# Decoder layer with block-sparse and forgetting attention on eight cores: squares before value copies, forget products a group later, rotary tables for two heads, and the last stage's loads and last tile in another order

**Profiler page.** How to read it: one execution, slowest core, us unless ns; L and a number is a source line. 1 busy time by engine, 2 the same in 40 slices (tenths; PEclk the granted TensorE clock), 3 DMA queues, 4 the chain that set the end, 5 groups by cost and what they waited for, 6 DMA issues and landing times.

```text
span 3017.4 us, 65434 instructions; the slowest of 8 cores (2982.8 to 3017.4 us)
## 1 busy us (share of the span) xinstructions
PE 2879.4 (95%) x19508; PEld 1627.6 (54%) x19508; DVE 1643.8 (54%) x3402; ACT 1397.8 (46%) x2614; POOL 454.4 (15%) x557
## 2 busy tenths in 40 slices
PE   5888999999999999999999999999999899899997
PEld 2344444445666666666566656665666455444443
DVE  5535434142777767776886776577574144333332
ACT  3333220103777767777566655565566200134343
POOL 0000002130000010000121111112111133122222
PEclk9899999999999999999999999999999999999998
DMA  7354537464454434434455465466556577722322
GB/s 208 147 143 124 138 79 195 123 181 98 86 98 89 99 75 91 92 67 88 85 130 123 107 124 133 104 137 132 127 121 132 175 211 213 259 74 74 111 74 75
DMA packets 213779, 372.87 MB, mean 124 GB/s; under 512 B 44320, under 2 KB 159136, under 8 KB 205216
## 3 DMA queue, kind: packets, MB, share of 16 engines
q1 hardware_dynamic: 159696, 261.52, 28.8%
q0 software_dynamic: 24560, 93.43, 18.6%
q10 hardware_dynamic: 29184, 13.63, 1.6%
HBM read 391.04 MB, written 97.12 MB: 162 GB/s over the span
## 4 chain that ended last, share of the span: by engine, by line
PE 86%; DMA 5%; DVE 4%; issue 2%; ACT 1%; POOL 1%; ACTq 0%; SPq 0%; DVEq 0%; POOLq 0%
PE ps L1302 34%; PE ps L1299 13%; PE ps L1349 10%; PE ps L1327 9%; PE ps L1400 6%; PE ps L1449 6%; PE ps L1409 5%; DVE arena L1720 1%; DMA arena<-MK_s 1%; DMA bigb<-c_big 1%; DMA arena<-PG_s 1%; DMA arena<-TB_s 1%; PE ps L1457 1%; DVE arena L1706 1%; PE ps L1263 0%
## 5 line engine op out<-in xcount | busy, mean ns | idle before, releaser
L1302 PE MATMUL ps<-arena 128*128 128x384 bf16 (+1 forms) x6400 | 1432.1, 348 | 10.8 <-ACT arena L1551 5.6
L1302 PEld LDWEIGHTS ps<-arena 128*128 128x128 bf16 x6400 | 626.1, 99 | 427.8 <-issue 39.5
L1582 ACT ACTIVATE arena<-arena 128x384 bf16<-128x384 f32 (+3 forms) x880 | 533.1, 620 | 227.0 <-DVE arena L1799 192.3
L1349 PEld LDWEIGHTS ps<-arena 128*128 128x128 bf16 x5408 | 441.9, 98 | 313.8 <-issue 42.0
L1349 PE MATMUL ps<-arena 128*128 128x129 bf16 x5408 | 596.2, 221 | 15.2 <-DVE arena L1819 9.6
L1586 ACT ACTIVATE arena<-ps 128x384 bf16<-128x384 f32 (+3 forms) x880 | 438.2, 498 | 326.3 <-PE ps L1327 324.6
L1327 PE MATMUL ps<-arena 128*128 128x384 bf16 (+3 forms) x1760 | 581.7, 331 | 5.9 <-DVE arena L1799 5.7
L1799 DVE TENSOR_TENSOR arena<-ps,arena 128x384 f32<-128x384 f32 (+3 forms) x880 | 489.4, 565 | 164.3 <-PE ps L1327 153.4
L1299 PE MATMUL ps<-arena 128*128 128x512 bf16 x2048 | 499.5, 385 | 12.5 <-DVE arena L1720 9.9
L1819 DVE TENSOR_TENSOR arena<-arena 128x384 bf16<-128x384 bf16 (+2 forms) x832 | 343.3, 426 | 201.9 <-ACT arena L1586 189.3
L1299 PEld LDWEIGHTS ps<-arena 128*128 128x128 bf16 x2048 | 201.5, 99 | 221.3 <-issue 34.1
(11 more groups left out here) (115 smaller groups left out, 1734.1 us busy)
## 6 DMA issues: line engine op xcount, KB each, us to landing
arena<-w_main POOLq DMA_DIRECT2D x96, 512.0 KB, 6.2
arena<-MK_s SPq DMA_DIRECT2D x80, 384.0 KB, 5.8
arena<-V_s SPq DMA_DIRECT2D x16, 1032.0 KB, 5.5
arena<-w_v POOLq DMA_DIRECT2D x32, 512.0 KB, 10.4
arena<-x_T SPq DMA_DIRECT2D x16, 1024.0 KB, 8.3
arena<-TB_s SPq DMA_DIRECT2D x32, 512.0 KB, 4.8
arena<-SG_s SPq DMA_DIRECT2D x16, 832.0 KB, 7.1
arena<-x_tok SPq DMA_DIRECT2D x13, 1024.0 KB, 5.1
```

The source lines that it names most:

```text
L1302: ins = e.matmul(pk[:, 0:w], lhsT=B.wk[P.wk[gk, a] % 3][:, c, :], rhs=B.hT[t][:, c, :], start=(c == 0), stop=(c == NCH - 1))
L1349: ins = e.matmul(ps[b][:, col:col + 129], lhsT=B.PT[n % 6][:, j * 128:(j + 1) * 128], rhs=B.V[par][:, kt, :], start=(kt == 0 and j == j0), ...
L1582: e.activation(out=B.PT[n % 6][:, c_lo:w], in_=B.Sp[n % 3][:, c_lo:w], func=AF.Exp, bias=B.ccol[:, i, kt:kt + 1], scale=1.0).then_inc(a_P, 1)
```

**Old kernel.**

| what | value |
| --- | --- |
| three timed runs | 3020.28 us median (3019.37 to 3204.72) |
| the profiled execution | 3019.57 us; span of core 7, 3017.4 us |
| odd cores, span | 3015.4 to 3017.4 us |
| even cores, span | 2982.8 to 2985.7 us |
| TensorE busy, core 7 | 2879.4 us (95%) |
| VectorE, ScalarE, GpSimd busy | 54%, 46%, 15% |
| share of TensorE in the chain that ended last | 86% |
| the two f32 transposes of a chunk (L1429), start to start of what follows | 0.21 us |
| last gate product's end, first of the last chunk's start | 2979.13, 2984.15 us |
| last sigmoid starts, final multiplication starts and lasts | 3001.23, 3007.42, 2.35 us |

**Computes.**

```python
h = rmsnorm(x, g_norm)                       # (4, 4096, 2048)
qa, ka, va, za, qb, kb, vb, fb, zb, ga, gb = split(h @ w_in)
oa = moba_attention(rope(qa), rope(ka), va)  # 8 heads of 128, top 3 past blocks of 256 keys + own
logf = log_sigmoid(fb + b_f)
ob = fox_attention(qb, kb, vb, logf)         # 8 heads, logits + sum of logf, causal
ya = (oa * silu(za)) @ w_branch_a
yb = (ob * silu(zb)) @ w_branch_b
mixed = sigmoid(ga) * ya + sigmoid(gb) * yb
x = x + mixed @ w_out
pg = sigmoid(rmsnorm(x, g_ple) @ w_ple_gate)
x = x + (p @ w_ple_up) * pg                  # p: 256 wide
out = rmsnorm(x, g_final)
```

**Patch.** In the first phase all four squares of a tile stand ahead of the value groups, and a forget product stands one group later (on the odd cores' second part, at five groups behind its normalisation). The odd cores take context heads 8 to 15 in pairs, so that one rotary table serves two groups. The computation of the rotary angles is put down in three pieces. The loads of the branch weights, of the gated values (GT) and of the sigmoid gates are issued between the last gate blocks. The gate weights of the last stage come in four blocks of columns, not of rows. The embeddings `p` are transposed on the host and converted in GpSimd's load, so that their transposes and a copy fall away. The last chunk is turned into other banks and another buffer ahead of the fourth gate product of the chunk before; its last addition is on VectorE and its final multiplication and store are in four pieces on two queues. The first forget product waits for its own weights alone.

```diff
@@ load_wk
-        while self.wk_next < len(self.wk_list):
+        total = len(self.wk_list)
+        while self.wk_next < total + 3:
...
-            self.items.append(("LW", x))
+            self.items.append(("LW", x) if x < total else ("LB", x - total))
@@ plan (rotary tables)
-        for i in range(8, 16):
+        for i in (range(8, 16, 2) if odd else range(8, 16)):
             for t in (ctx if odd else own):
-                for g in ([("Kc", i, t, 0)] if odd else [("K", i, t, 0), ("Q", i, t, 0)]):
+                for g in ([("Kc", i, t, 0), ("Kc", i + 1, t, 0)] if odd else [("K", i, t, 0), ("Q", i, t, 0)]):
@@ plan (behind the windows)
+        self.group(late[1])
         add(("END",))
-        for g in late[1:]:
+        for k, g in enumerate(late[2:]):
+            if k < 4:
+                add(("GL", k))
             self.group(g)
@@ before_odd (the same order for even cores in plan)
         for t in self.ctx[1:-1]:
             for j in range(4):
+                add(("XS", t + 2, j))
+            for j in range(4):
                 self.group(("V", 0, t, j))
-                add(("XS", t + 2, j))
             self.normal(t + 2)
-            self.forget(t)
             for i in range(3):
-                self.group(("Kc", i, t, 0))
                 for q in ((0, 1), (2,), (3,))[i]:
                     add(("LX", t + 3, q))
+                self.group(("Kc", i, t, 0))
+                if i == 0:
+                    self.forget(t)
...
         for k, x in enumerate(range(6, 10)):
+            n = 8 * k + 4 if k else 2
             for q in range(4):
-                at.setdefault(8 * k + q, []).append(("XS", x, q))
+                if k:
+                    at.setdefault(8 * k, []).append(("XS", x, q))
                 if x < 9:
-                    at.setdefault(8 * k + 6, []).append(("LX", x + 1, q))
-            at.setdefault(8 * k + 5, []).append(("XN", x))
-            at.setdefault(8 * k + 7, []).append(("F", NORM[x][0]))
+                    at.setdefault(n + 1, []).append(("LX", x + 1, q))
+            at.setdefault(n, []).append(("XN", x))
+            at.setdefault(n + 5, []).append(("F", NORM[x][0]))
...
-        for i in range(8, 12):
+        for pair in (8, 10, 12, 14):
             for t in self.ctx:
-                self.group(("Kc", i, t, 0))
-        for t in self.ctx:
-            for j in range(TILES[t][1]):
-                self.group(("V", 3, t, j))
-        for i in range(12, 16):
-            for t in self.ctx:
-                self.group(("Kc", i, t, 0))
+                self.group(("Kc", pair, t, 0))
+                self.group(("Kc", pair + 1, t, 0))
+            if pair == 10:
+                for t in self.ctx:
+                    for j in range(TILES[t][1]):
+                        self.group(("V", 3, t, j))
@@ sync_program
+            elif kind == "LB":
+                n = it[1]
+                x = len(P.wk_list) + n
+                if n == 0:
+                    e.wait_ge(d_cast, 16 * 66)
+                e.wait_ge(pe_g, P.wk_end[x - 3])
+                e.dma_start(out=wabr[x % 3], in_=WAB_s[n]).then_inc(d_wab[x % 3], 16)
...
-        e.dma_start(out=PGr[:, 0:4, :], in_=PG_s[0:4].rearrange("c p t -> p c t")).then_inc(d_pg[0], 16)
-        e.dma_start(out=upr, in_=UP_s.rearrange("c p t -> p c t")).then_inc(d_tail, 16)
-        for c4 in range(1, 4):
-            e.dma_start(out=PGr[:, 4 * c4:4 * c4 + 4, :],
-                        in_=PG_s[4 * c4:4 * c4 + 4].rearrange("c p t -> p c t")).then_inc(d_pg[c4], 16)
+        for b in range(4):
+            e.dma_start(out=PGr[:, :, b * 512:(b + 1) * 512],
+                        in_=PG_s[:, :, b * 512:(b + 1) * 512].rearrange("c p t -> p c t")).then_inc(d_pg[b], 16)
+            if b == 0:
+                e.dma_start(out=upr, in_=UP_s.rearrange("c p t -> p c t")).then_inc(d_tail, 16)
@@ tensor_program
-            for c in range(2):
-                ins = e.transpose(out=ps[6][:, c * 128:(c + 1) * 128], in_=pin[t % 2][:, c * 128:(c + 1) * 128], identity=ident32[:])
-            ins.then_inc(pe_h2T, 1)
...
+            lhs = mxt[no % 2] if t == no - 1 else h2T
             for b in range(4):
+                s = 4 * t + b
+                if t == no - 2 and b == 3:
+                    turn(no - 1)
@@ scalar_program
-            elif kind == "END":
-                e.wait_ge(pe_PV, len(P.steps))
-                stores_done(e, d_gt, len(P.qtiles))
-                for c in range(16):
-                    e.dma_start(out=B.GTr[:, c, :], in_=GT_s[:, c, 0:P.no * 128]).then_inc(d_gtl[c], 16)
+            elif kind == "GL":
+                k = it[1]
+                if k == 0:
+                    e.wait_ge(pe_PV, len(P.steps))
+                    stores_done(e, d_gt, len(P.qtiles))
+                e.dma_start(out=B.GTr[:, 4 * k:4 * k + 4, :], in_=GT_s[:, 4 * k:4 * k + 4, 0:P.no * 128]).then_inc(d_gtl[k], 16)
@@ gpsimd program
+        def embeddings(t):
+            if t >= 2:
+                e.wait_ge(pe_pg, 8 * (t - 1))
+            e.dma_start(out=pT[t % 2], in_=p_T[P.c0 + t]).then_inc(d_pin[t % 2], 16)
```

More of the change, by code:

```diff
@@ L355, in plan @@
         self.tab_next = 0
-        for i in range(8, 16):
+        for i in (range(8, 16, 2) if odd else range(8, 16)):
             for t in (ctx if odd else own):
-                for g in ([("Kc", i, t, 0)] if odd else [("K", i, t, 0), ("Q", i, t, 0)]):
+                for g in ([("Kc", i, t, 0), ("Kc", i + 1, t, 0)] if odd else [("K", i, t, 0), ("Q", i, t, 0)]):
                     self.tab_of[g] = len(self.tabs)
                 self.tabs.append(t)
-        self.tab_left = [1 if odd else 2] * len(self.tabs)
+        self.tab_left = [2] * len(self.tabs)
         self.tab_end = [None] * len(self.tabs)
@@ L410, in plan @@
                             add(("LX", t + 3, q))
+                    self.group((kind, 0, t, 0))
+                    if k == 0:
+                        self.forget(t)
             t = own[-1]
@@ L427, in plan @@
         self.turn_tile(len(self.qtiles) - 1)
+        self.in_windows, self.turn = False, -1
+        for b in range(3):
+            self.bank_free[b] = ("a_P", len(self.steps))
+        for b in (3, 4):
+            self.bank_free[b] = ("v_On", self.oend[-1])
+        self.group(late[1])
         add(("END",))
-        for g in late[1:]:
+        for k, g in enumerate(late[2:]):
+            if k < 4:
+                add(("GL", k))
             self.group(g)
-        assert self.piece_next == len(self.pieces) and self.wk_next == 32 + 48 + 16 * (len(ctx) > 0)
+        assert self.piece_next == len(self.pieces) and self.wk_next == 35 + 48 + 16 * (len(ctx) > 0)
     def normal(self, x):
@@ L502, in before_odd @@
         self.forget(t)
+        for j in range(4):
+            add(("XS", 6, j))
         for j in range(TILES[t][1]):
@@ L530, in before_odd @@
             x = n // 3
[L531 to L534, removed]
+            if x < 9:
+                add(("TA", x, n % 3))
+            if n % 3 == 0 and x + 2 < 9:
+                add(("LP", x + 2))
+            self.group(g)
             if n % 3 == 2 and x < 9:
@@ L838, in build_program @@
     d_gfin = sem("d_gfin")
-    d_gtl = [sem("d_gtl%d" % i) for i in range(16)]
+    d_gtl = [sem("d_gtl%d" % i) for i in range(4)]
     d_sgl = [sem("d_sgl%d" % i) for i in range(2)]
@@ L902, in build_program @@
     p_x3 = sem("p_x3")
+    v_x3 = sem("v_x3")
     a_x3sq = sem("a_x3sq")
@@ L919, in build_program @@
     upr = bf_at(143360, 4096).rearrange("p (c t) -> p c t", t=D)
-    pin = [f32_at(151552 + 1024 * i, 256) for i in range(2)]
+    pT = [bf_at(151552 + 512 * i, 256).rearrange("p (c t) -> p c t", t=128) for i in range(2)]
     tu = [f32_at(153600 + 2048 * i, 512) for i in range(2)]
@@ L1022, in sync_program, with gates @@
         n_ctx = len(P.kst)
+        no, nt = P.no, P.nt
+        def gates(n):
+            if n >= 2:
+                e.wait_ge(v_ta, 2 * nt * (n - 1))
+            e.dma_start(out=sgl[n % 2][:, :, 0:no * 128],
+                        in_=SG_s.rearrange("(w n) p t -> n p w t", n=16)[n][:, :, 0:no * 128]).then_inc(d_sgl[n % 2], 16)
         for it in P.items:
@@ L1152, in sync_program @@
                             in_=B.sg[y % 3][:, 0:w]).then_inc(d_sg[y % 3], 16)
-            elif kind == "END":
-                e.wait_ge(d_cast, 16 * 66)
-        no, nt = P.no, P.nt
+            elif kind == "LB":
[5 more added lines that the diff above has]
+                e.dma_start(out=wabr[x % 3], in_=WAB_s[n]).then_inc(d_wab[x % 3], 16)
+            elif kind == "END":
+                if P.odd:
+                    e.wait_ge(p_rp, len(P.rope))
+                    e.wait_ge(v_M, P.n_min)
+                else:
+                    e.wait_ge(pe_g, P.wv_end[-1])
+                    stores_done(e, d_vs, len(P.vtile))
+                stores_done(e, d_sg, P.gates["G", 17, P.own[-1], 0] + 1)
+                for n in range(2):
+                    gates(n)
         units = 32 * nt
```

(133 more changed lines are left out.)

55 lines of the change are left out of this document (14 added, 41 removed).

**Estimate beforehand.** TensorE, busy 95%, was taken to bound the slowest (odd) cores. Terms 32.7 + 14 + 17 + 5 + 3 + 5 + 3.5 + 2 - 5 = 77 us, so 3020 - 77 = 2943 us, range 2930 to 2962.

**Effect.** The kernel now needs 1.5% less time.

The changed kernel takes 2973.38 us (median; 2971.91 to 2976.06), beside 3021.09 us for the kernel before: a ratio of 0.9845, 95% interval 0.9826 to 0.9864. One run of the kernel before (3204.72 us) fell in a slower state of the chip; ratios and intervals in this text leave such runs out and medians keep them, and without it the gain is 46.9 us. The profiled execution took 2974.0 us. The odd cores took 3015.4 to 3017.4 us before and 2964.0 to 2972.4 us after, the even cores about 2984 us before and 2915.3 to 2924.5 us after. So the odd cores still end last, by more than before.

The account below looks back on a forecast made before the run.

Parts of the forecast that it names:

- First phase: Before the third value stage: norm and forget products' waits go, 32.7 us, plus 14 us of clock and 2 us of small pieces.
- Pairs of context heads: Context heads 8 to 15 on odd cores: late weight requests at two pair borders were charged as a 5 us loss.
- The forecast's own way to the other side: Squares fill ScalarE and VectorE, value groups wait, clock stays low, pair borders stall 5 us or more: no less than 3025 us.
- Branch stage: Behind the attention windows: blocked copies (5.6 us), branch-weight waits (7.4 us) and about 4 us at low clock go, 17 us.
- Gate weights by columns: Last stage: 5 us gained from the 6.6 us wait for gate weights and the slow products after it.
- Chunks and tail: Last stage: embedding transposes 3 us, last chunk's earlier and shorter gate product 5 us, split final multiplication and store 3.5 us.
- That the even cores would gain nearly as much and stay ahead: Even cores, 34 us shorter, keep similar gaps and gain nearly as much, so odd cores still end last.

**Why the prediction was wrong.**

The forecast was 2943 us, 77 us less than before, with a range of 2930 to 2962; measured were 2973.38 us, 47.7 us less. The direction was right, the size was not: with 1.6% the gain lies within the 2% to which a chance of 0.15 had been given. The two profiled executions, from which the stages below are read, lie 45.0 us apart on their slowest cores, 32 us short of the 77.

**First phase: right in its sum, not in its parts.** 32.7 us of gaps, 14 us of clock and 2 us of small ones were to go, 48.7 us in all; the third value stage of the slowest core began 47.5 us earlier, at 334.98 instead of 382.52 us (45 to 54 us when each odd core is compared with itself). TensorE's gaps up to there fell by 28.4 us, from 66.3 to 37.9. The forget products' waits of 13.5 us and the first one's 3.25 us went as forecast, but the norm products' waits fell by 11.5 us and not by 19.2: the four between 90 and 220 us are gone, and in their place one of 5.06 us stands at 218.59 us, and an earlier one grew from 1.74 to 4.37 us. The clock made up for it: the same 1781 products kept TensorE busy for 296.6 us instead of 315.9, 19.3 us less where 14 were expected, as the mean granted clock rose from 0.92 to 0.97. Before, 48 products of 128x512 took 11.88 and 13.34 us behind gaps of 5.4 and 5.3 us, and 10.52 us at the full clock. That the two errors nearly cancel is luck. With this part of the change alone the kernel took 2986.05 us beside 3026.94 us.

**Pairs of context heads: the step that failed.** Two context heads were now projected in turn, tile by tile, and where one pair gives way to the next, weights for the next pair's second head must have arrived. The forecast charged 5 us for two such borders, from the median time of a weight load (6.2 us) and the lead of two groups of products (6 us). This assumes that the request leaves when the buffer falls free. It did not: TensorE waited 16.98 and 7.58 us for key weights and then ran slowly for about another 5 us, and the stage as a whole took 26.6 us more than before (24 to 26 us when each odd core is compared with itself). This is the main cause of the missing gain, 22 of the 32 us. With the pairs undone and all else as changed the kernel took 2950.56 us, beside 2974.64 us for the changed kernel on the same chip, and the waits were gone. The forecast's own way to the other side had named border stalls of 5 us and more; they came, but value groups did not wait for their copies and the clock did not stay low, so 3025 us did not result. (Its sum does not give 3025 either: 30 us of gain less 30 us of new waits is 3020.)

The requests stand in GpSimd's instruction order behind the rotary sums of the groups before, and these lagged. TensorE began the first pair at 400.59 us and the first sum started at 420.61 us, as the first rotary table (issued at 402.04 us, beside 2 MB of value weights and a value store) took 16.2 us to land where the median of such loads was 4.4 us. From there each sum took 3.64 us against 3.45 us for a group of products, so that the lag was never made up. The request due at 430.8 us left at 447.29 us. At the second border no table was late, but a sum had waited 6.75 us for a key store, and the request left 7.0 us late. The lag is no younger than the change: in the kernel before, the first sum started 19.5 us behind the same point,

```profile
467.67 1.26 POOL L2044 TENSOR_TENSOR arena<-arena 128x512 bf16<-128x512 f32 x1 [16.72 <-DVE arena L1691]
```

and with heads one after the other this hid behind a lead of some 30 us. Two runs part the causes. With the first tables loaded earlier, the waits were 8.23 and 6.82 us and the time 2967.0 us: the table accounts for half of the first wait. With the sums moved to VectorE and the tables as late as ever, one wait of 1.06 us was left on the slowest core and the kernel took 2949.06 us. So the order in one queue turned a new dependency of 1 to 2 us into 24.6 us of waiting. The Trainium skill, page "TensorE: Matmul & The Clock Gate", section "Architectural detail: the array is 16× 32×32, not 1× 128×128", says that ScalarE and VectorE take their instructions strictly first in, first out, and so does GpSimd for each of its processor cores. The traces agree for GpSimd: both late requests left 1.2 us behind the start of the last sum ahead of them, though their buffers had been free for 16.5 and 7.0 us. The Trainium skill's page "DMA: Bandwidth & Descriptors", section "SWDGE vs HWDGE vs iDMA", says that a load which converts its type can only be issued from GpSimd; the key weights are float32 in memory and bfloat16 on the chip, and no run here tried another queue for them.

**Branch stage: right places, too large.** 17 us were expected from the copies blocked by load issues (5.6 us), the branch weights (7.4 us) and the low clock behind them. Both waits went, but the stretch from the late gate blocks to the first output product fell by only 6.0 us (231.7 to 225.8 us). TensorE now waits 2.46 and 5.26 us for the gated values. Their loads, 6.8 MB on this core, start only when the last head's values have been stored (2340.70 us), and the last of them landed 29.4 us after its issue, at 2376.9 us, while all queues of the core together moved about 274 GB/s. That the two waits taken away had been hiding this transfer was read from the trace; no run tested it.

Nor is the loss independent of the pairs. With the pairs undone this stretch took 215.6 to 219.7 us on the odd cores, the last load of gated values 21.4 to 23.9 us and TensorE's wait for them at most 2.5 us. The attention windows, to which nothing was done, moved the other way: 1625.1 to 1627.3 us before, 1621.3 to 1625.9 us in the changed kernel (5.7 us less between the two slowest cores, which nobody foresaw), 1628.3 to 1629.5 us with the pairs undone. Windows and branch stage together took 1857.8 to 1859.5 us before, 1846.5 to 1850.8 us in the changed kernel and 1844.3 to 1848.0 us with the pairs undone. Read together they gained 11.7 of the 17 us on the slowest core, which is the sounder figure; why the time moves between them is open.

**Gate weights by columns: right.** 5 us expected, 4.5 us found (53.2 to 48.8 us between first and third output product; 2.7 to 4.4 us when each odd core is compared with itself), although a new wait of 2.29 us for the mixed values came with it.

**Chunks and tail: too large by 3.5 us.** Expected were 11.5 us: 3 from the embedding transposes, 5 from the last chunk and 3.5 from its tail. A chunk takes 30.25 instead of 30.47 us as expected, but ten chunks gained 0.5 us and not 2, since the first of them ran at the low clock behind the new wait (12.20 instead of 10.52 us for 48 products). The last chunk gained 6.2 us. The tail from the last sigmoid to the end gained only 1.3 us (16.2 to 14.9): the final multiplication in four pieces takes 2.74 us instead of 2.35, and from its start to the end of the span pass 9.3 us instead of 10.0, so pieces and a second queue together bring 0.7 us there.

That the even cores would gain nearly as much and stay ahead held: they gained about 63 us, more than the odd ones.

**What to carry to other kernels.**

A reordering that shortens the distance between a buffer's last use and the first use of what is loaded into it next must be costed from the time at which the request can leave its queue, not from the load's landing time alone: look at what stands ahead of it in the issuing engine's order, and how late that already runs. An engine's lag that costs nothing is a debt that the next change may call in; a queue that carries requests for the bottleneck is best kept free of work that waits for others. And a wait taken away can bare a transfer that ran beneath it, so take the gain as the difference to the next arrival, not as the whole wait.

**What the runs showed of the hardware.**

- A load of a rotary table (384 or 512 KB) landed in 4.4 us in the median of 20, and the first two of them in 16.2 and 16.9 us, issued beside four converting loads of 512 KB each (which took up to 15 us themselves) and a value store.
- Closing gaps of 3 to 5 us brought back more than the gaps: up to the third value stage the gaps fell by 28.4 us, and the same 1781 products took another 19.3 us less, at a mean granted clock of 0.97 instead of 0.92.
- Behind a stop of 17 us the next 144 products took 32.38 us, against 29.53 us behind one of 1.06 us; behind one of 7.58 us they took 31.44 us.
